# Score steps, second route and next-pass steps placed over other slots of two gather windows

### What is the reference?

```python
def peer(h, w_q, sub_keys, u, v):
    q = (h @ w_q).reshape(B, T, PEER_HEADS, 2, PEER_QDIM // 2)
    s = jnp.einsum('bthpd,hpnd->bthpn', q, sub_keys).astype(jnp.float32)
    s1, i1 = lax.top_k(s[..., 0, :], PEER_TOPK)
    s2, i2 = lax.top_k(s[..., 1, :], PEER_TOPK)
    ...
    top_s, pos = lax.top_k(cand_s, PEER_TOPK)
    idx = jnp.take_along_axis(cand_i, pos, axis=-1)
    gate = jax.nn.softmax(top_s, axis=-1)
    ...
    def one_block(args):
        h_i, i_i, g_i = args
        act = jax.nn.gelu(jnp.einsum('td,ted->te', h_i, u[i_i]), approximate=False)
        return jnp.einsum('te,ted->td', (g_i * act).astype(h.dtype), v[i_i])
```

### What does the change do?

In both windows only the first head is routed ahead of the first slot. The two score steps that the second head needs are taken right behind the dots of slots 0 and 1, and its route in five parts behind the dots of slots 2 to 6; its exponentials move to slot 12 of the window. The other score steps of the opening go over slots 1 to 34 instead of 1 to 19 (first window), and 1 to 28 instead of 1 to 13 (second). The steps of the next pass begin after them, and end where they ended before, without their last twelve; these twelve score steps go over 96 slots from slot 246 (first window) and from slot 628 (second). The modulation steps of layer 1 (26 steps) go over slots 342 to 402 instead of 293 to 384, and the context norm and projection of layer 1 over 402 to 420 instead of 384 to 408. No arithmetic is added or removed.

```diff
@@ tables @@
-        BESIDE = {0: table_of((c_prep(0)[READY[0]:], 1, 19), (c1, 19, 14 * TOPK + 8),
-                              ([1.8] + [3.4] * 24 + [1.0], 2 * S1 + LAG + 1, 3 * S1), (c_norm(2) + c_proj(2), 3 * S1, 3 * S1 + 24),
-                              (c2, 3 * S1 + LAG + 4, 4 * S1 + LAG - 8)),
-                  4: table_of((c_prep(2)[READY[2]:], 4 * S1 + 1, 4 * S1 + 13), (c3, 4 * S1 + 13, 4 * S1 + 6 * TOPK + 8))}
+        BESIDE = {0: table_of((c_prep(0)[READY[0]:], 1, 34), (c1[:-12], 34, 14 * TOPK + 8),
+                              ([1.0] * 12, 2 * S1 - 10, 2 * S1 + 86), ([1.8] + [3.4] * 24 + [1.0], 2 * S1 + 86, 3 * S1 + 18),
+                              (c_norm(2) + c_proj(2), 3 * S1 + 18, 3 * S1 + LAG + 4), (c2, 3 * S1 + LAG + 4, 4 * S1 + LAG - 8)),
+                  4: table_of((c_prep(2)[READY[2]:], 4 * S1 + 1, 4 * S1 + 28), (c3[:-12], 4 * S1 + 28, 4 * S1 + 6 * TOPK + 8),
+                              ([1.0] * 12, 5 * S1 - 12, 5 * S1 + 84))}
@@ ScalarE, gathers @@
                 exps(8 * T0)
-                exps(8 * T0 + 1)
...
+                    if slot == S1 * T0 + 12:
+                        exps(8 * T0 + 1)
@@ VectorE, ready_and_route @@
                 route(8 * T_OF[p])
-                next(steps)
-                next(steps)
-                route(8 * T_OF[p] + 1)
                 return steps
@@ VectorE, gathers, behind the dot of each slot @@
+                    if slot - S1 * T0 < 2:
+                        next(steps)
+                    if slot == S1 * T0 + 2:
+                        parts = route_in_parts(8 * T0 + 1)
+                    if S1 * T0 + 2 <= slot < S1 * T0 + 7:
+                        next(parts)
```

### What does the profiler show before the change?

One profiled execution on the slowest core, in us unless ns is written; L12 is line 12 of the kernel. 1 busy time (PEld: TensorE's weight loads), 2 busy tenths in 40 slices (PEclk: granted clock), 3 DMA queues, 4 the chain that ended last, 5 costly groups with the idle time before them and its releaser, 6 DMA issues.

```text
span 2857.2 us, 23082 instructions
## 1 busy us (share of the span) xinstructions
PE 1963.9 (69%) x7346; PEld 825.4 (29%) x7346; DVE 1695.9 (59%) x4224; ACT 382.2 (13%) x786; POOL 1691.4 (59%) x1542
## 2 busy tenths in 40 slices
PE   6998858878878865555566566677758775555456
PEld 2455732223433421111112111224624351111011
DVE  2334785667967785555447656633688776565541
ACT  1120111011311110000101111111112110110100
POOL 0000237766767777776667776761237757777775
PEclk9987978988888987777778776788868897766768
DMA  6472669999999999999999999993779999999998
GB/s 231 147 265 74 215 224 386 406 403 380 326 341 390 399 407 360 374 394 404 404 404 386 394 390 356 373 350 130 248 271 344 378 393 362 356 363 372 367 371 323
DMA packets 315336, 961.16 MB, mean 336 GB/s; under 512 B 27968, under 2 KB 62928, under 8 KB 314832
## 3 DMA queue, kind: packets, MB, share of 16 engines
q0 software_dynamic: 221184, 805.40, 74.2%
q1 hardware_dynamic: 89872, 146.34, 14.5%
q10 hardware_dynamic: 4160, 7.95, 0.8%
HBM read 958.53 MB, written 1.05 MB: 336 GB/s over the span
## 4 chain that ended last, share of the span: by engine, by line
POOL 31%; PE 21%; DMA 18%; issue 13%; DVE 12%; another core or an unknown queue 3%; ACT 1%; SPq 0%; ACTq 0%; DVEq 0%; POOLq 0%
POOL v_rows L424 16%; POOL u_rows L424 15%; DMA v_rows<-in_peer_v,idx_turned 12%; PE ps L782 6%; PE ps L548 5%; DVE u_rows L1575 4%; DMA u_rows<-in_peer_u,idx 3%; PE ps L713 2%; DMA wring<-in_peer_w_q 2%; PE ps L751 1%; PE ps L454 1%; PE ps L492 1%; PE ps L464 1%; DMA wring<-in_mod_w 1%
## 5 line engine op out<-in xcount | busy, mean ns | idle before, releaser
L782 PE MATMUL ps<-v_rows,spread_w 128*32 128x512 f32 x3072 | 975.9, 783 | 641.4 <-DMA v_rows<-in_peer_v,idx_turned 579.5
L1575 DVE CUSTOM_DVE_ANT_0 u_rows<-u_rows,h 128x1024 f32<-128x1024 f32 x768 | 934.0, 1225 | 632.1 <-DMA u_rows<-in_peer_u,idx 552.5
L424 POOL DMA_INDIRECT u_rows<-in_peer_u,idx x768 | 842.5, 1097 | 762.1 <-DVE idx L1504 401.8
L424 POOL DMA_INDIRECT v_rows<-in_peer_v,idx_turned x768 | 846.6, 1102 | 389.3 <-issue 198.7
L782 PEld LDWEIGHTS ps<-v_rows,spread_w 128*32 128x32 f32 x3072 | 194.3, 128 | 1285.9 <-issue 1276.9
L548 PE MATMUL ps<-wring,arena 128*128 128x512 f32 x560 | 265.2, 626 | 19.0 <-DVE arena L1124 10.2
L751 PE MATMUL ps<-arena,wring 128*128 128x256 f32 (+1 forms) x1024 | 193.5, 346 | 18.2 <-DMA wring<-in_peer_w_q 16.1
L751 PEld LDWEIGHTS ps<-arena,wring 128*128 128x128 f32 x1024 | 165.5, 205 | 58.3 <-issue 21.5
L548 PEld LDWEIGHTS ps<-wring,arena 128*128 128x128 f32 x560 | 108.5, 201 | 175.3 <-issue 157.1
L454 PE MATMUL ps<-table,arena 128*128 128x128 f32 x432 | 85.3, 328 | 89.4 <-ACT arena L833 24.3
L1028 ACT ACTIVATE act_w<-act_w 128x16 f32<-128x16 f32 x48 | 10.4, 216 | 826.6 <-DVE act_w L1575 484.1
(11 more groups left out here) (186 smaller groups left out, 1590.4 us busy)
## 6 DMA issues: line engine op xcount, KB each, us to landing
wring<-in_mod_w SPq DMA_DIRECT2D x48, 1024.0 KB
wring<-in_peer_w_q SPq DMA_DIRECT2D x32, 1024.0 KB
wring<-in_ab_w_in SPq DMA_DIRECT2D x28, 1024.0 KB
wring<-in_swa_w_in SPq DMA_DIRECT2D x14, 1024.0 KB
u_rows<-in_peer_u,idx POOLq DMA_INDIRECT x768
v_rows<-in_peer_v,idx_turned POOLq DMA_INDIRECT x768
wring<-in_ab_w_out SPq DMA_DIRECT2D x8, 1024.0 KB
wring<-in_swa_w_out SPq DMA_DIRECT2D x8, 1024.0 KB
```

What stands on the lines that cost most here:

```text
L424: nc.gpsimd.indirect_dma_start(out=ring[:, n, :], out_offset=None, in_=table, in_offset=bass.IndirectOffsetOnAxis(ap=index, axis=0)).then_ ...
L782: mm = nc.tensor.matmul(PS[32 * q:32 * q + 32, 6 + e, :], spread_w[:, s // PAIR % 2, 32 * c:32 * c + 32], VB[:, x % NV, e * 512:(e + 1) * ...
L1575: nc.vector.tensor_tensor_reduce(UB[:, slot % NU, :], UB[:, slot % NU, :], H2[:, g // 8 % 3, :], 1.0, 0.0, ALU.mult, ALU.add, av_[:, 0, g ...
```

### How long did it take before?

| what | value |
|---|---|
| time, median of three runs | 2868.34 us (2859.9 to 2868.83) |
| profiled execution, its own time / its span | 2859.1 us / 2857.2 us |
| busy, share of the span: PE, VectorE, ScalarE, GpSimd | 69%, 59%, 13%, 59% |
| DMA | 961.16 MB, mean 336 GB/s |
| of it the gathers (queue of GpSimd) | 805.40 MB, 74.2% of 16 engines |
| chain that ended last | POOL 31%, PE 21%, DMA 18%, issue 13%, DVE 12% |

### What did the forecast say?

VectorE, not DMA, was taken to bound the openings of the gather windows. The terms -14 - 10 - 8 + 15 gave about -17 us, from 2868 to 2851 us, range 2826 to 2876.

### What happened to the run time?

Change in run time: -0.46%.

The median is 2853.22 us against 2862.71 us for the kernel before, timed beside it on the same chip (20 runs each). The ratio is 0.9954 with a 95% interval of 0.9935 to 0.9972: faster, by 9.5 us in the medians and by 13 us in the ratio. The ratio is an estimate of its own and not the quotient of the medians, 0.9967; one execution of the change (2883.76 us), which ran at a granted clock of 0.73 where the others had 0.81 to 0.82, is left out of it.

What follows compares the result with a forecast made beforehand.

Steps and rivals of the forecast that it cites:

- VectorE bounds the openings, and work taken out of them pays: Opening of each gather window: VectorE, not DMA, is the bound; work taken out gives 12 to 15 and about 10 us.
- the `v` gather at 428.18 us: First window: read as the first v gather, 117 us after the first index list; 12 to 15 us to come off.
- The second route behind the first slots would be about neutral, a wait of some 3 us: First opening: the route moves but is not removed, since VectorE is the bound; the first dot waits some 3 us.
- The head of the next pass is what leaves the opening: First opening: slots 19 to 34 of the next pass leave, with projection, norm and transposes some 22 us on the chain.
- A thinner middle recovers 8 us: Stretch 700 to 860 us, 341 GB/s against 404: 25 us of slack, of which the thinner table may recover 8.
- 6 MB of weights cost 15: Both gather streams: weights now loading beside them, some 6 MB at 404 GB/s, give back 15 us.
- The packed modulation steps hold TensorE: Slower case (0.16, 2885 us): 26 modulation steps packed into 60 slots instead of 91 hold TensorE's order.
- the head of the next pass, pushed later: Slower case (0.16, 2885 us): stalls of the next pass's head hold both gather streams, costing more than the openings give.

### Why was the prediction right in its total, and where it missed?

The prediction was 2851 us, 17 us faster; measured were 2853.2 us against 2862.7 us, ratio 0.9954 (0.9935 to 0.9972), and in a repeat 0.9962 (0.9943 to 0.9982). The way, the range and the rough size held: the forecast ratio, 0.994, lies inside the interval. One step had the wrong sign, several terms the wrong size, and the total owes part of its fit to luck, as shown below.

**The main cause.** The gain comes from the new tables (in which slot each step is taken), and the new place of the second route takes part of it back. Two kernels that ran on one chip and differ only in the tables took 2883.83 us (tables of before, second route behind the first slots) and 2859.83 us (the change): the tables are worth 24.0 us. The same second-route move in the kernel before, with nothing else changed, made it slower, 2883.83 us against 2869.09 us, ratio 1.0043 (1.0022 to 1.0064): 14.7 us lost. What is left is the 9.3 us by which the change beat before there. An independent run points the same way: with the route put back ahead of the first slot and the new tables kept, the ratio to before was 0.9894 (0.9859 to 0.9929; five executions, on another chip), clearly below the 0.9954 and 0.9962 of the change.

**VectorE bounds the openings, and work taken out of them pays: right.** In the first 36 slots VectorE is busy 95.7 of 107.5 us before and 84.0 of 91.7 us after. The prediction gave the two openings 12 to 15 and 10 us; they shrank by 15.8 and 17.4 us, and came to the same lengths within 0.3 us when the change ran again. Both numbers are net of the cost of the moved route (next step): the new tables alone shortened the openings by 22.4 and 22.0 us. The prediction misread one row: the `v` gather at 428.18 us is the third, the first was issued at 420.83; it came 15.8 us sooner after the change, counted from slot 0. The second opening shrank partly because weights load later: 99.00 us at 295 GB/s are 29.2 MB before, 81.56 us at 305 GB/s are 24.9 MB after, and the missing 4.3 MB would take 11 us at 404 GB/s further on; between slot 548 and the last gather 5.9 of the 17.4 us were given back.

**The second route behind the first slots would be about neutral, a wait of some 3 us: wrong.** The prediction gave the move no term in its sum, since VectorE's work stays the same. But in the 12 us between the first index list and the first dot VectorE was working on the second route while GpSimd filled its ring of six buffers, so the landing of the first rows was hidden. With the route moved, VectorE reaches the first dot early and can do nothing else in its order; it waited 6.0 us in the first opening and 4.8 us in the second, where the kernel before shows no such wait in either (here the first; what waited for what, us in total, times, longest):

```profile
DVE u_rows L1574 <- DMA u_rows<-in_peer_u,idx: 6.0, 1, 6.0
```

The route move alone lengthened the openings by 6.4 us (107.5 to 113.9) and 4.5 us (99.0 to 103.5). These 11 us are most of the loss of 12 to 15 us that its times show; the rest was not traced to a stretch. The first gather was issued at 308.22 us and its dot began at 313.28 us, 5.1 us later; three more gathers were issued before that. The Trainium skill (DMA: Bandwidth & Descriptors, section Anatomy of one DMA — SWDGE (gpsimd) path) gives about 2.0 us plus the bytes at 436 GB/s for one such DMA; for 512 KB that is an estimate of 3.2 us, and this trace has the longer time.

**The head of the next pass is what leaves the opening: right, but not all of it.** With the head out and the score steps still packed into the first slots, the first opening took 99.7 us. The kernel that has the same route order and the old tables took 113.9 us, so the head is worth 14 us; spreading the score steps, as the change does, takes another 8 us by slot 36, of which 4.6 us are left at slot 56. In the time this spreading can't be told from nothing (ratio to before 0.9964 with packed steps, 0.9962 and 0.9954 without).

**A thinner middle recovers 8 us, and 6 MB of weights cost 15: two sizes missed.** The weights are moved, not added, so the prediction counted their arrival and forgot their departure. Slots 36 to 232 took 598.8 us instead of 610.5 at an unchanged 380 GB/s: the 11.7 us are bytes that left, and hardly any slack was recovered. Slots 232 to 424 took 606.7 us instead of 590.7, 16 us more. They moved some 2.6 MB more, which is 6 us at 404 GB/s. The rest is a lower rate in slots 232 to 344, where the late score steps run, 374 against 387 GB/s: 336.35 us x (387 - 374) / 404 = 11 us. Why the score steps lower the rate there was not isolated; when the change ran again, VectorE, which takes all steps in order, stood 36.9 us in five waits before score steps in these slots (the profile doesn't name what ended them), and in the kernel before 4.7 us. By slot 512 another 8 us were lost, so that the slots from 36 to 512 cost 12 us net, and the slots behind 548 the 5.9 us named above: 18 us, where the prediction had 7.

**Why the total fits: partly luck.** In the two profiled executions the openings gave 33 us and not 24, and the slots between and behind them took back 18 us and not 7. The two misses, 9 and 11 us, nearly cancel. Of the 15 us that are left at the last gather, 4 were won in the first window and 11 in the second.

**The packed modulation steps hold TensorE: not seen.** With 26 steps in 60 slots instead of 91, DMA moved 402 GB/s in slots 344 to 424, against 400 before.

**Would the head of the next pass, pushed later, cost more than the openings give?** The prediction named this, as a stall of both gather streams, as the way to a slower kernel. Without the second half of the change it does cost as much as they give. With only the openings changed, the first opening was 91.6 us long and the ratio still only 0.9991 (0.997 to 1.0012): the next pass, whole in fewer slots, made slots 36 to 232 last 635.5 us, where a kernel on the same chip with the old openings and the last twelve score steps moved away needed 605.1. That one had a ratio of 1.001 (0.9987 to 1.0032). Of the 30 us between them some 16 are bytes and 14 a lower rate; which wait lowers it was not traced. Neither half shows a gain. With both halves in place (on the same chip, with the score steps still packed) slots 36 to 232 took 601.3 us and the ratio was 0.9964 (0.9943 to 0.9985): the short openings are kept when the twelve steps make room behind them. In the ratios alone this is not beyond doubt, since this interval touches that of the openings alone. In the kernel with the openings alone the slowing route order is included, so its tables alone may be worth a few tenths of a per cent; this was not run.

### What carries over to other kernels?

Before work is moved behind the start of a pipeline, ask what the engine will do until the first transfer lands: work that looks late may be what hides that landing. Work taken out of a stretch bound by one engine pays only if the stretch that takes it has room, so move load to where both the engine and DMA are slack, and test the halves of such a change separately. A load that is moved changes two stretches: subtract its bytes where they leave before counting them as a cost where they arrive.

### What did the runs show of the hardware?

In a bandwidth-bound stretch beside two gather streams, weight loads ran with no loss of rate (400 to 402 GB/s in slots 344 to 424, with 8 MB more in them), so that their price there was their bytes; in slots 232 to 344, beside the late score steps, the rate fell from 387 to 374 GB/s. The openings, which VectorE bounds, repeat closely between chips (91.7, 91.5 and 91.6 us in three kernels with the same opening), while whole executions of one kernel spread by 1% and more and its medians differ by 0.8% between chips (2862.7 to 2886.0 us for the kernel before).
